# The front of a fused two-block kernel: order of the first loads, first normalisation and first projection

## The edit

- ScalarE's queue issues the identity matrix (before: all four masks, first on SyncE's queue) and the nine small column vectors; SyncE's queue starts with x, then the first half of `hv`, the filter net's inputs, the second half of `hv`, the gate weights and the other three masks.
- ScalarE squares all token tiles; VectorE, not ScalarE, multiplies x by the reciprocal root.
- A PSUM bank of turned data holds two row blocks by 256 tokens. ScalarE writes `x_high` straight from PSUM, with the norm's weight as its scale; VectorE writes `x_low` straight from PSUM with one scalar_tensor_tensor. The pass through the buffer `turned` is gone here (it stays in the later norms).
- `hv` is computed by the general `project`: per piece 24 matmuls of 512 columns in place of two passes of 24 of 256. The filter net's three products stand behind pieces 0, 1 and 2.
- GpSimd makes the low parts of `hv` before it prepares the gate weights.

```diff
@@ -140,7 +140,7 @@
     def end(h):
         return [(what, h, d) + m for d in range(2) for what, m in (("in", ()), ("nd", (0,)), ("nd", (1,)))]
 
-    o = [("cols",)] + norm(0) + group("hv") + [("fcols",), ("f", 0), ("f", 1), ("f", 2), ("gate",)]
+    o = [("cols",)] + [("nT", 0, half, j) for half in range(2) for j in range(4)] + group("hv") + [("fcols",), ("f", 0), ("f", 1), ("f", 2), ("gate",)]
     o += [("ft", q, t, d) for q in range(2) for t in range(NT) for d in range(2)]
     o += [("K", q, c, f, odd) for q in range(2) for c in range(2) for f in range(NF) for odd in range(2)]
     o += group("hx1") + turned(8, 12) + group("hx2") + turned(12, 16) + group("mq") + turned(16, 20)
@@ -398,9 +398,9 @@
         piece_used = sem("piece_used")
         xh_ready, xl_ready = sem("xh_ready"), sem("xl_ready")
         act_high, act_split = sem("act_high"), sem("act_split")
-        (ld_cols, ld_masks, ld_fcols, ld_filter, ld_filt_w4, ld_window, ld_dft, ld_rows, ld_gate, ld_fb, ld_mix_post,
+        (ld_ident, ld_cols, ld_masks, ld_fcols, ld_filter, ld_filt_w4, ld_window, ld_dft, ld_rows, ld_gate, ld_fb, ld_mix_post,
          ld_mlp_post, ld_final, ld_pool, ld_count, stored) = (sem("ld_" + n) for n in (
-             "cols masks fcols filter filt_w4 window dft rows gate fb mix_post mlp_post final pool count stored").split())
+             "ident cols masks fcols filter filt_w4 window dft rows gate fb mix_post mlp_post final pool count stored").split())
         dve_step, act_step, pool_step = sem("dve_step"), sem("act_step"), sem("pool_step")
         masks_ready = sem("masks_ready")
         consts_set, v1_ones = sem("consts_set"), sem("v1_ones")
@@ -486,13 +486,15 @@
             eng.wait_ge(high_ready, n + 1)
             eng.tensor_tensor(lo, src, hi.bitcast(F32), ALU.subtract).then_inc(split_ready, 1)
 
-        XT_ORDER = [("nT", 0, t, half) for t in range(NT) for half in range(2)]
+        FIRST_ORDER = [("nT", 0, half, j) for half, j in ((0, 0), (0, 1), (1, 0), (0, 2), (1, 1), (0, 3), (1, 2), (1, 3))]
+        XT_ORDER = list(FIRST_ORDER)
         XT_ORDER += [("yT", j) for j in (4, 5, 6, 7, 0, 1, 2, 3)]
         XT_ORDER += [("nT", s, t, half) for s in (1, 2) for t in range(NT) for half in range(2)]
         XT_ORDER += [("mix_pool", j) for j in range(PW // P)] + [("mT", j) for j in (3, 4, 5, 0, 1, 2)]
 
         XH = {name: n + 1 for n, name in enumerate(XT_ORDER)}
-        XL = {name: n + 1 for n, name in enumerate(nm for nm in XT_ORDER if nm[0] in ("nT", "mix_pool"))}
+        XL = {name: n + 1 for n, name in enumerate(
+            nm for nm in XT_ORDER if nm[0] == "mix_pool" or (nm[0] == "nT" and nm[1]))}
 
         def stepper(eng, step):
 
@@ -538,16 +540,8 @@
                         parts.append((to[:, 2 * i:2 * i + 2, :], src[:, k0:k1 + 1:k1 - k0, :]))
                     load_unit(u, parts)
 
-            sp.dma_start(masks[:, :, :], a["c_masks"].rearrange("m p n -> p m n")).then_inc(ld_masks, 16)
             for t in range(NT):
                 sp.dma_start(x[:, t, :], x_tok[:, t, :]).then_inc(ld_x[t], 16)
-            for name, row in (("norm_mix_pre", ROW_MIX_PRE), ("conv_b", ROW_CONV_B), ("norm_mlp_pre", ROW_MLP_PRE),
-                              ("mlstm_norm_w", ROW_MLSTM_W), ("hyena_norm_w", ROW_HYENA_W), ("norm_g_2", ROW_NORM2),
-                              ("pool_scale_2", ROW_POOL)):
-                src = a[name] if name[-2:] != "_2" else a[name].rearrange("l n -> (l n)")
-                src = src.rearrange("(r p) -> r p", p=P)
-                sp.dma_start(colrows[row:row + src.shape[0], :], src).then_inc(ld_cols, 16)
-            sp.dma_start(colrows[0:3 * NCT, :], a["conv_w"].rearrange("w (r p) -> (w r) p", p=P)).then_inc(ld_cols, 16)
             weights("hv", [0])
             for n in range(3):
                 sp.dma_start(frows[n:n + 1, :], a[f"filt_b{n + 1}"].rearrange("(a n) -> a n", a=1)).then_inc(ld_fcols, 16)
@@ -555,9 +549,10 @@
             sp.dma_start(zT, a["c_z"]).then_inc(ld_filter, 16)
             for n in range(3):
                 sp.dma_start(filt_w[n], a[f"filt_w{n + 1}"]).then_inc(ld_filter, 16)
+            weights("hv", [1])
             sp.dma_start(gate_w[:, :, :], a["w_in"].rearrange("(k p) n -> p k n", p=P)[:, :, OFF_GATE:OFF_GATE + 16])\
               .then_inc(ld_gate, 16)
-            weights("hv", [1])
+            sp.dma_start(masks[:, 1:4, :], a["c_masks"].rearrange("m p n -> p m n")[:, 1:4, :]).then_inc(ld_masks, 16)
             sp.dma_start(filt_w4, a["filt_w4"]).then_inc(ld_filt_w4, 16)
             sp.dma_start(window, a["c_window"].rearrange("(t p) c -> p t c", p=P)).then_inc(ld_window, 16)
             sp.dma_start(window_b, a["c_window_b"]).then_inc(ld_window, 16)
@@ -751,29 +746,30 @@
                     turn_norm(s, t - 2)
 
 
-            pe.wait_ge(ld_masks, 16)
+            pe.wait_ge(ld_ident, 16)
             pe.wait_ge(ld_cols, 16 * 8)
             made(pe.transpose(tile(("cols",))[:, 0:N_ROWS], colrows, ident[0:N_ROWS, 0:N_ROWS]), ("cols",))
-            for t in range(NT - 1):
-                turn_norm(0, t)
-            last = turn_tiles(0, NT - 1)
-            for name, *_ in GROUPS["hv"][3]:
-                tile(name)
-
-            pe.wait_ge(ld_fcols, 16 * 4)
-            made(pe.transpose(tile(("fcols",))[0:FHID, 0:6], frows, ident[0:6, 0:6]), ("fcols",))
-            pe.wait_ge(ld_filter, 16 * 4)
-            made(pe.matmul(tile(("f", 0))[0:FHID, :], filt_w[0], zT, start=True, stop=True), ("f", 0))
-            for tokens in (range(NT // 2), range(NT // 2, NT)):
-                wait_x([("nT", 0, t, half) for t in tokens for half in range(2)])
-                for i in range(4):
-                    if tokens[0] == 0 and i == 2:
-                        turn_norm(0, NT - 1, last)
-                    n = {(0, 3): 1, (NT // 2, 2): 2}.get((tokens[0], i))
-                    if n:
-                        pe.wait_ge(hidden_ready, n)
-                        made(pe.matmul(tile(("f", n))[0:FHID, :], filt_w[n], hidden, start=True, stop=True), ("f", n))
-                    project_first("hv", i, slice(tokens[0] * P, (tokens[-1] + 1) * P), tokens)
+            first_tiles = [[tile(("nT", 0, half, j)) for j in range(4)] for half in range(2)]
+            for t in range(NT):
+                pe.wait_ge(xn_ready, t + 1)
+                for k in range(ND):
+                    at_col = (k % 2) * 2 * P + (t % 2) * P
+                    mm = pe.transpose(first_tiles[t // 2][k // 2][:, at_col:at_col + P], xn_first[:, t, k * P:(k + 1) * P], ident)
+                    if t % 2 and k % 2:
+                        made(mm, ("nT", 0, t // 2, k // 2))
+
+            for i in range(4):
+                for half in range(2):
+                    taken(pe, ("nT", 0, half, i))
+                project("hv", [i])
+                if i == 0:
+                    pe.wait_ge(ld_fcols, 16 * 4)
+                    made(pe.transpose(tile(("fcols",))[0:FHID, 0:6], frows, ident[0:6, 0:6]), ("fcols",))
+                    pe.wait_ge(ld_filter, 16 * 4)
+                    made(pe.matmul(tile(("f", 0))[0:FHID, :], filt_w[0], zT, start=True, stop=True), ("f", 0))
+                elif i < 3:
+                    pe.wait_ge(hidden_ready, i)
+                    made(pe.matmul(tile(("f", i))[0:FHID, :], filt_w[i], hidden, start=True, stop=True), ("f", i))
             pe.wait_ge(gate_w_ready, 4)
             o = tile(("gate",))
             for k in range(ND):
@@ -1218,21 +1214,37 @@
                 free(ac.activation(sig[q][:, :, j * P:(j + 1) * P],
                                    full(ac, name)[:, :].rearrange("p (t c) -> p t c", t=NT), ACT.Copy), name)
 
-            for t in range(NT + 1):
-                if t < NT:
-                    ac.wait_ge(ld_x[t], 16)
-                    square_x(0, t)
-                if t >= 1:
-                    normed(0, t - 1)
-            take_norm(0, 0)
-            take_norm(0, 1)
-            highs("hv", 0)
-            take_norm(0, 2)
-            highs("hv", 1, 2, 3)
-            sine(0)
-            take_norm(0, 3)
-            sine(1)
-            sine(2)
+            def take_first(name):
+
+                _, _, half, j = name
+                o = full(ac, name)
+                for kk in range(2):
+                    k = 2 * j + kk
+                    i = ac.activation(xh[:, k, half * 2 * P:(half + 1) * 2 * P], o[:, kk * 2 * P:(kk + 1) * 2 * P], ACT.Copy,
+                                      scale=scol(ROW_MIX_PRE + k))
+                i.then_inc(xh_ready, 1)
+
+            ac.dma_start(ident, a["c_masks"][0]).then_inc(ld_ident, 16)
+            ac.dma_start(colrows[0:3 * NCT, :], a["conv_w"].rearrange("w (r p) -> (w r) p", p=P)).then_inc(ld_cols, 16)
+            for name, row in (("norm_mix_pre", ROW_MIX_PRE), ("conv_b", ROW_CONV_B), ("norm_mlp_pre", ROW_MLP_PRE),
+                              ("mlstm_norm_w", ROW_MLSTM_W), ("hyena_norm_w", ROW_HYENA_W), ("norm_g_2", ROW_NORM2),
```

(53 more changed lines are left out.)

## What the kernel has to compute

```python
def rms_norm(x, w):
    xf = x.astype(jnp.float32)
    y = xf * lax.rsqrt(jnp.mean(xf * xf, axis=-1, keepdims=True) + EPS)
    return (y * w.astype(jnp.float32)).astype(x.dtype)
...
        hn = rms_norm(x, norm_mix_pre)
        proj = (hn @ w_in).astype(f32)
        cv = short_conv3(proj[..., :N_CONV], conv_w.astype(f32), conv_b.astype(f32))
...
        filt = hyena_filters(S, filt_w1, filt_b1, filt_w2, filt_b2, filt_w3, filt_b3,
                             filt_w4, filt_freq)
```

## Where the time went without the edit

| | us |
|---|---|
| median of 3 executions | 1162.89 (1156.06 to 1163.07) |
| profiled execution, span | 1170.5 |
| TensorE busy (PE) | 1087.8 (93%) |
| VectorE, ScalarE, GpSimd busy | 542.3, 422.7, 271.7 |
| chain that ended last, by engine | PE 77%, DVE 13%, ACT 4%, issue 3%, POOL 2%, DMA 1% |

### Its profile

One profiled execution on the slowest core, in us unless ns is written; L12 is line 12 of the kernel. 1 busy time (PEld: TensorE's weight loads), 2 busy tenths in 40 slices (PEclk: granted clock), 3 DMA queues, 4 the chain that ended last, 5 costly groups with the idle time before them and its releaser, 6 DMA issues.

```text
span 1170.5 us, 13235 instructions
## 1 busy us (share of the span) xinstructions
PE 1087.8 (93%) x4954; PEld 852.2 (73%) x4954; DVE 542.3 (46%) x872; ACT 422.7 (36%) x789; POOL 271.7 (23%) x256
## 2 busy tenths in 40 slices
PE   4999989799797889999999999998998999999997
PEld 3745776575556779888878888878777677778786
DVE  4474666935959552222233333444398331112523
ACT  6301543322144552232332232344344333243632
POOL 5060003524826021121110000010332322062001
PEclk8999999898899989999999999999998898687999
DMA  9210221211100612333323223331122211010111
GB/s 307 79 33 4 72 84 61 70 39 36 36 19 1 208 44 73 85 96 108 92 87 108 94 86 108 103 118 48 55 82 73 81 64 64 1 64 4 69 36 73
DMA packets 68103, 86.75 MB, mean 74 GB/s; under 512 B 4466, under 2 KB 48100, under 8 KB 67981
## 3 DMA queue, kind: packets, MB, share of 16 engines
q1 hardware_dynamic: 68045, 85.98, 23.1%
HBM read 83.87 MB, written 2.10 MB: 73 GB/s over the span
## 4 chain that ended last, share of the span: by engine, by line
PE 77%; DVE 13%; ACT 4%; issue 3%; POOL 2%; DMA 1%; SPq 0%; POOLq 0%; DVEq 0%; ACTq 0%
PE bank L644 20%; PE bank L645 20%; PE bank L646 20%; PE bank L1060 3%; PE bank L797 3%; PE bank L1084 3%; PE bank L845 2%; PE bank L1073 2%; DVE weight_low L487 2%; DVE main L1998 1%; DVE top L1997 1%; ACT weight_high L1166 1%; PE bank L745 1%; DVE main L2015 1%; PE bank L1063 1%
## 5 line engine op out<-in xcount | busy, mean ns | idle before, releaser
L1166 ACT ACTIVATE weight_high<-raw_weights 128x1024 fp32r<-128x1024 f32 (+2 forms) x118 | 117.5, 999 | 353.6 <-PE bank L646 346.4
L487 DVE TENSOR_TENSOR weight_low<-raw_weights,weight_high 128x1024 fp32r<-128x1024 f32 (+1 forms) x84 | 109.0, 1301 | 252.8 <-ACT weight_high L1166 252.7
L644 PE MATMUL bank<-x_high,weight_high 128*128 128x512 f32 (+1 forms) x544 | 211.8, 389 | 11.1 <-DVE weight_low L487 10.4
L645 PE MATMUL bank<-x_low,weight_high 128*128 128x512 f32 (+1 forms) x544 | 209.3, 385 | 0.0
L646 PE MATMUL bank<-x_high,weight_low 128*128 128x512 f32 (+1 forms) x544 | 208.7, 384 | 0.0
L644 PE MATMUL bank<-weight_high,x_high 128*128 128x512 f32 (+2 forms) x496 | 190.5, 384 | 16.1 <-DVE weight_low L487 7.6
L646 PE MATMUL bank<-weight_high,x_low 128*128 128x512 f32 (+2 forms) x496 | 188.8, 381 | 0.0
L645 PE MATMUL bank<-weight_low,x_high 128*128 128x512 f32 (+2 forms) x496 | 188.6, 380 | 0.0
L644 PEld LDWEIGHTS bank<-x_high,weight_high 128*128 128x128 f32 x544 | 105.6, 194 | 35.2 <-DVE weight_low L487 13.0
L646 PEld LDWEIGHTS bank<-x_high,weight_low 128*128 128x128 f32 x544 | 105.5, 194 | 19.8
L645 PEld LDWEIGHTS bank<-x_low,weight_high 128*128 128x128 f32 x544 | 105.5, 194 | 19.3 <-issue 0.5
(11 more groups left out here) (282 smaller groups left out, 1633.6 us busy)
## 6 DMA issues: line engine op xcount, KB each, us to landing
raw_weights<-in_w_in SPq DMA_DIRECT2D x32, 512.0 KB, 4.7
raw_weights<-in_w_mlp_in SPq DMA_DIRECT2D x32, 512.0 KB, 5.2
raw_weights<-in_w_mlp_out SPq DMA_DIRECT2D x32, 512.0 KB, 4.3
raw_weights<-in_w_in SPq DMA_DIRECT2D x28, 384.0 KB, 3.8
raw_weights<-in_w_out SPq DMA_DIRECT2D x16, 512.0 KB, 4.6
x<-in_x SPq DMA_DIRECT2D x8, 512.0 KB, 6.1
out<-main SPq DMA_DIRECT2D x4, 512.0 KB, 2.6
raw_weights<-in_w_in SPq DMA_DIRECT2D x4, 390.0 KB, 4.3
```

The lines of the kernel that those rows point to most:

```text
L487: eng.tensor_tensor(lo, src, hi.bitcast(F32), ALU.subtract).then_inc(split_ready, 1)
L644: pe.matmul(o, lh, rh, start=start, stop=False)
L645: pe.matmul(o, lh, rl, start=False, stop=False)
L1166: ac.activation(hi, src, ACT.Copy).then_inc(high_ready, 1)
```

## Expected

Arrivals and turning bound the front before the first hv matmul, TensorE after it. Hv 6 us earlier, 2 us from wider matmuls, less 1.2 at the gate: gate product near 46 instead of 52.8, kernel 1156 us, range 1149 to 1162.

## Timing with the edit

Run time went down by 0.56%.

The changed kernel takes 1154.67 us (median of 19 executions, 1150.83 to 1160.06) against 1161.28 us before (19 executions, 1156.06 to 1174.96). The ratio is 0.9944 with a 95% interval of 0.9922 to 0.9967: some 6.5 us, or 0.56%, faster. The prediction said 1156, within 1%.

A forecast was written before the change was run, and what follows sets the result against it.

The forecast's parts named there:

- The gate product starts near 46 us, the kernel takes 1156.: Behind hv: the gate product starts near 46 us instead of 52.8, all that follows keeps its length, 1156 us in all.
- The start of hv, forecast at 16.4: Front: hv starts at about 16.4 us instead of 22.44, set by GpSimd's low part of 2.35 us; 6 us gained.
- ScalarE's last square at 11.4: Front, on ScalarE: the last square ends near 11.4 us, 2.7 earlier, with no normalise or mask load between.
- The forecast's 1.1 us for eight turns: Front, on TensorE: turning takes 1.1 us, after root 0.9 and normalise about 1, putting the last turned tile near 14.
- The half-clock stretch: Within hv: TensorE's stretch at half clock, until about 27.6 us before the change, comes again at the same length.
- Wider matmuls bring 2 us.: Within hv: 192 matmuls of 256 columns take 24 us, 96 of 512 take 22; 2 us gained.
- The filter net's first product: Ahead of hv: filter work no longer stands before hv; no separate size given.
- The gate waits some 1.2 us longer.: Behind hv's last piece: third sine, two high parts and convolution bias make the gate product wait some 1.2 us longer.
- The way to the other side that was named, slow sine steps beside GpSimd,: Within hv: VectorE's sine steps stay slow, TensorE idles and loses clock; gives back 8 us, 1164 us; no own chance.

## Afterwards

### Why the prediction was right

**The main cause.** The kernel became 0.56% faster (ratio 0.9944, 0.9922 to 0.9967) because the first projection hv (first group of weights) starts 4.15 us earlier and then runs at full clock, so that the gate product behind it starts at 46.06 us instead of 52.80; what follows keeps this lead. The 6.74 us are 4.15 from the start, about 2.3 from the clock, and 0.96 from matmuls of 512 columns in place of 256, less 0.42 for small work within hv (the filter net's first product came in at 1.21 us, the turning of the last token tile went out at 0.79) and less 0.26 for the gate's longer wait.

The compute path did it, not the loads: with the loads put back as before and all else changed, the gate product still started at 48.06 (4.74 of the 6.74 us); with the new loads alone it started at 51.89 (0.91 earlier), and the timed ratio was 0.9996. Within the compute path two parts need each other: VectorE's normalise in place of ScalarE's, and the direct split of the turned data from PSUM in place of two steps through a buffer in SBUF. With the new loads the gate product started at 51.89 with neither, at 50.95 with the normalise moved, at 49.54 with the direct split, and at 46.06 with both (the last three also have the wide hv, worth 0.96). With one of the two alone the half clock was there, with both it was not. The timed ratios of the kernels with one part put back (0.995 to 0.9982) have intervals that overlap, so the parts are told apart by their traces alone, one for each kernel.

**"The gate product starts near 46 us, the kernel takes 1156."** 46.06 and 1154.67. That the sum came so near is in part luck: it had 6 us for the earlier start of hv, 2 for hv itself and 1.2 lost at the gate, and these were 4.15, 2.85 and 0.26. The first was 1.85 us too large, the other two together 1.79 too small.

**The start of hv, forecast at 16.4, was at 18.29: the first mis-sized term.** The forecast had ScalarE's last square at 11.4, the last tile turned and the high part of the first weights done near 14, and GpSimd's low part behind it. ScalarE's last square ended sooner than that, by 10.7, but the chain ran elsewhere: the high part ended at 15.60. VectorE's first normalise began at 9.71 only, though its root had been there since 8.15, because the copy of the column vectors stands ahead of it on VectorE, and the last of the small vectors, issued at 4.04 on ScalarE's queue, landed at 8.81. That this holds hv was shown by the loads put back: vectors turned 1.99 us later, hv 1.99 later. Then the first ten turns took 2.38 us at the lower pace of 0.21; at the 0.11 seen from 14 us on they would have taken some 0.9 less, an estimate. The forecast's 1.1 us for eight turns is the 1.10 of the eight that ran at the faster pace in the kernel before. ScalarE stood idle for 2.41 us, until 13.08, with the first weights' high part queued behind four pieces of x_high; whether it would help to move it into that gap was not tried. The last tile was turned at 16.02, which no longer mattered to the start.

**The half-clock stretch, forecast to come again at the same length, did not come: the step that failed.** Before the change the granted clock was 0.58 from 20 to 25 us and 0.74 from 25 to 30, at 0.21 us a matmul of 256 columns against 0.12; some 25 matmuls at 0.09 more are 2.3 us, an estimate. In the changed kernel it was 1.00 from the start of hv on. TensorE's pause ahead of hv had shrunk from 3.84 us to 2.27. With the normalise back on ScalarE the pause was 3.94, and the clock was 0.66 from 20 to 25 us; with the two-step split it was 3.55, and 0.66 again; with the loads back as before 2.58, and 1.00. One run does not fit a rule of the single pause: with the normalise alone moved in the old kernel the pause was 2.25 us, then came a product of six columns, another 0.43 us of idling and the filter product, and the clock was 0.71 from 20 to 25 us and 0.60 from 25 to 30. That run differs ahead of the pause too: its 24 turns took 5.38 us, all at the lower pace, and ended at 18.84 us only. So short idling ahead of hv goes with the full clock in the new front, in three kernels against two; that the pause is the cause is not shown by itself, and what exactly the clock looks at was not separated. The Trainium skill, in "TensorE: Matmul & The Clock Gate", section "Part 1: The HAM clock gate", says that the hardware sets this clock by how busy the array has recently been. The other runs agree with that: 0.58, 0.50, 0.66 and 0.66 from 20 to 25 us behind pauses of 3.84, 4.04, 3.94 and 3.55, and 1.00 behind 2.58, 2.27 and, with hv cut into 256-column matmuls, 1.74.

**"Wider matmuls bring 2 us."** They brought 0.96 us, the second mis-sized term: with every hv matmul cut in two of 256 columns, hv took 26.64 us instead of 25.68. The narrow ones stand 0.121 us apart at full clock (72 of them from 35.42 to 44.03 in the kernel before), and two of them take 0.24 where a wide one takes 0.233. The forecast counted them at 0.125, from a stretch of 5 us whose first 0.4 us still belonged to the filter product; 192 times 0.004 is 0.8 us of the missing 1. That hv still became 2.85 us shorter is due to the clock. The filter net's first product, which the forecast counted as gone from ahead of hv, stands within it now and costs 1.21 us there; the forecast had no term for that, nor for the 0.79 us of turning that left.

**"The gate waits some 1.2 us longer."** This term was too large as well: it waits 0.26 longer (2.09 us from the last hv matmul's start, 1.83 before). Sine argument and sine of the first hidden layer took 5.15 us (25.22 to 30.37), a little under a piece, as forecast; the third sine ended at 42.87, 1.1 us before the last hv matmul, so only the rest of ScalarE's queue, two high parts and the bias, stood behind it.

**The way to the other side that was named, slow sine steps beside GpSimd,** did not come about here, as GpSimd's last low part of hv ended at 26.67 and one step alone was slow (1.29 us for 0.42). It did come about with the two-step split put back: steps of 1.45 and 2.50 us, and TensorE idle for 1.88 us. The mechanism was right, and it is the direct split that keeps the kernel out of it.

### What to carry to other kernels

When one engine holds the chain (here ScalarE: squares, normalise, high parts), moving one job off it paid only where the engine that took it lost a job in the same change; try the pair, not the parts. Let the pass that competes with GpSimd read one operand from PSUM. And read an early gain at a fixed point soon behind it (here the gate product's start): it repeated to some tenths of a microsecond in most kernels, with one 0.76 us off behind unchanged loads, while whole executions of one kernel spread over 9 to 19 us and a profiled pair differed by 13 us more, late in the same instructions, at a granted clock of 0.69 against 1.00. Check too at which pace the first turns of a kernel run before their time goes into a sum.

### What the runs showed of the hardware that was not expected

- A VectorE tensor_tensor of 128x512 float32 with both inputs in SBUF took 0.683 us by itself and up to 2.871 us beside GpSimd's two-input operations; the one with an input in PSUM took 0.673 to 0.684 throughout, and the direct split 0.475 to 0.484 in all 16 cases. The Trainium skill, in "SBUF — State Buffer", section "Who interferes with whom", says that a VectorE instruction with two SBUF inputs contends with a GpSimd instruction that reads SBUF, and one with at most one SBUF input outside the two-port modes does not; these durations agree on both counts.
- GpSimd's two small steps to a root took 1.24 and 0.85 us beside VectorE's normalises, where they take 0.57 and 0.30. It cost nothing here, as TensorE was still turning earlier tiles.
- The identity and eight column vectors, issued from ScalarE's queue between 0.74 and 4.35 us, held ScalarE's first square back: it began at 5.67 us, where it had begun at 5.22 although x now stands first on SyncE's queue. The last vector, 1 KB, took 4.77 us to land beside x and the first weights.
- The first turns ran at the lower pace in every kernel, 0.21 us apart against 0.11 later, up to about 14 us in the changed kernel and to the last of 24 turns with the normalise alone moved, while the view of the granted clock gives 1.00 there.
- With the normalise back on ScalarE the half clock began only after hv had run for over 1 us (from 21.4 us, with hv from 20.16): the clock fell late, in the work that followed the pause, and cost some 1.6 us there.
